# A hybrid streaming encoder layer on eight cores: TensorE without its two rows of twelve products of ones around the first token sums

## The chip, the cores and the metric

One Trainium2 chip, all eight NeuronCores of it, four to a die. The time is that of one launch in microseconds on the device, of the slowest core. Three executions of the kernel before gave 681.93, 682.6 and 684.41 us; the median is 682.6 us.

## The reference

One inference step of a one-layer encoder over 1024 prompt frames of width 1024 and 32 frames of a running stream that has 128 cached positions:

```python
h = rms_norm(x, lp['g_mix'])
z = h @ lp['w_in']
rq, rk, rv, rg, dq, dk, dv, ga, gb = jnp.split(z, SPLIT_IDX, axis=-1)
...
branch_a = o_r @ lp['w_ret_br']        # retention, 4 heads, keys of 128, values of 256
...
branch_b = o_d @ lp['w_da_br']         # differential attention, 4 heads, 2 maps each
m = jax.nn.sigmoid(ga) * branch_a + jax.nn.sigmoid(gb) * branch_b
x = x + m @ lp['w_out']
...
x = x + (jax.nn.silu(cg) * cv) @ lp['w_down']
x = x + jax.nn.sigmoid(rms_norm(x, lp['g_ple']) @ lp['w_ple_gate']) * (ple @ lp['w_ple'])
```

All values are float32. The part that matters here is the first line: `rms_norm` divides each token's 1024 features by the root of their mean square, and every projection of that token needs the result.

## The kernel before, in words

**Who does what.** Each core owns 128 prompt tokens and four running ones; it also computes what it needs of the seven other blocks of 128 tokens (the "past" tiles). "Own" tokens are kept with features on the partitions, 162 columns of them (32 running, 2 before the block, 128 of it), as `xo` and, normed and multiplied by the gain, as `ho`. The weights stream through the four slots of `wbuf` in the order of `STREAM` (line 58); SyncE issues their loads (lines 375 to 402), each when its slot has come free.

**The start.** On SyncE's queue stand the load of `xo` (line 377), the four parts of the first weights `rk` (381), three past tiles `xt` (383), a part of the constants (385), four more past tiles, then the next weights. GpSimd's queue loads the first part of the constants (413), which holds the gains.

- VectorE fills `ones`, a 128x128 tile of 1.0 (1257). ScalarE loads its table.
- When `xo` has landed, ScalarE squares one half of it (914), VectorE the other (1263), and VectorE adds the halves to `sq_half` (1265).
- TensorE multiplies `ones` into `sq_half` in four products that accumulate (551 and 552): every partition then holds the sum over all features. These are the first token sums.
- ScalarE takes the root (917). VectorE waits for the constants (1267), makes two small products (1268, 1269), then the reciprocal (1272), then `ho` in eight steps, one for each of the eight feature tiles (1274).
- TensorE's `blocks(0, "rk")` (566) multiplies the `rk` weights into `ho` in 32 products of 162 columns: four blocks of 128 features, eight products each. The first block waits for each `ho` in turn (`ho_done`, k + 1).
- TensorE then does the past tiles against the same weights (`project`, 594). Weights and tiles are split beforehand in a high and a low part, by ScalarE (`w_hi` 1023, `xs_hi` 1039), VectorE (`w_lo` 1287) and GpSimd (`xs_lo` 422); each product becomes three of 512 columns. Then follow the token sums of the first tiles (`token_squares(0)`, 557), more tiles and blocks in the order of `STEPS` (line 102), and, inside the step of the second weights, `token_squares(1)`, which waits for VectorE's summed squares of all tiles (`sqt_done`, 1296).

**Behind it** come the product of keys and tokens (`u`), the retention's new values, the attention, the gates, both branches, the output projection, the ConvFFN and the last gate: from about 205 us on all of it is one stream of TensorE work with the other engines beside it.

**The rows of ones.** TensorE's program begins with these lines; `mm` is line 525, to which the profile books nearly all products:

```python
            pe.wait_ge(S["ones_done"], 1)

            for _ in range(WARM_UP):
                mm(ps[:, 0, 0:P], ones[:, :], ones[:, :], True, True)
            pe.wait_ge(S["sqo_done"], 1)
            for k in range(KT // 2):
                last = mm(ps[:, 7, 0:QW], ones[:, :], sq_half[:, k, :], k == 0, k == KT // 2 - 1)
            last.then_inc(S["ssq_b_done"], 1)
            for _ in range(WARM_UP):
                mm(ps[:, 0, 0:P], ones[:, :], ones[:, :], True, True)
```

The loops are lines 548 and 554. Their results go to bank 0 of PSUM and are read by nobody; the first real product into that bank overwrites them. A product of float32 shows in the profile as two instructions, so a row of twelve shows as x24, the four sums as x8, the 32 products of `blocks` as x64.

Of the kernel before, what the change touches and what calls it, by code (L numbers as in the profile page):

```python
# [104 lines left out]

PAST_ITEMS = [n for n, (_, t) in enumerate(ITEMS) if t < OWN]
HALF = KT // 2
WARM_UP = 12
HALVES = 2 * len(PAST_ITEMS)
X_RING = 3  # L110
LAST_PAST = max(n for n, (_, t) in enumerate(ITEMS) if t < OWN)
# [64 lines left out]
def kernel_program(nc, t):  # L176
    with ExitStack() as ctx:
# [345 lines left out]
        def _(pe):  # L523
            def mm(out, lhs, rhs, start, stop):
                return pe.matmul(out, lhs, rhs, start=start, stop=stop)  # L525
# [21 lines left out]

            for _ in range(WARM_UP):
                mm(ps[:, 0, 0:P], ones[:, :], ones[:, :], True, True)
# [3 lines left out]
# [3 lines that stand above are left out]
# [1204 lines left out]
```

## Time and profile before

| what | value |
|---|---|
| median of three runs | 682.6 us (681.93 to 684.41) |
| the profiled execution's own time | 682.53 us |
| its span on the slowest core (core 4) | 680.8 us |
| spans of cores 0 to 7 | 680.4, 674.3, 679.7, 676.0, 680.8, 674.5, 675.5, 676.9 us |
| mean granted TensorE clock, cores 0 to 7 | 0.949, 0.955, 0.952, 0.952, 0.951, 0.953, 0.953, 0.954 |
| TensorE busy on core 4 | 663.4 us, 97% of the span |
| VectorE, ScalarE, GpSimd busy | 50%, 34%, 15% |

The span runs from the first to the last instruction of a core; the launch took 1.7 us more than the slowest span. The granted clock is given in parts of 2.4 GHz: 1.00 is 2.4 GHz, 0.50 is 1.2 GHz. Times in a timeline are from the start of that core's span.

### The profile page before, as it was taken

The numbers are of one execution on the slowest core, as the hardware profiler recorded it, in microseconds if no ns is written. First come the engines' busy times: TensorE is split into PE (matmuls) and PEld (weight loads), VectorE is DVE, ScalarE is ACT, GpSimd is POOL, SyncE is SP. The second block draws the span as 40 slices with busy tenths as digits, with TensorE's granted clock in tenths as the row PEclk, the third lists the DMA queues.
The fourth block names the chain that finished last, engine by engine and source line by source line (L and its number), as shares of the span: only waits on it lengthen the run. The fifth ranks groups of instructions, "written<-read, shape, count | busy, mean of one in ns | idle before, by whom it ended". The sixth has DMA issues, their size and how long they took to land.

```text
span 680.8 us, 10982 instructions; the slowest of 8 cores (674.3 to 680.8 us)
## 1 busy us (share of the span) xinstructions
PE 663.4 (97%) x4454; PEld 608.0 (89%) x4454; DVE 337.2 (50%) x662; ACT 232.8 (34%) x604; POOL 101.7 (15%) x155
## 2 busy tenths in 40 slices
PE   8999999999999999799999999999999999999997
PEld 8897898889877888798778799999999999999997
DVE  5776654866599521017778771211322356554113
ACT  3643525546375452012343443611000233231011
POOL 0566403540343000011000000000000100000000
PEclk9888888888899999899999998999999999999999
DMA  8923003004312710931344530004478788887892
GB/s 248 334 92 124 25 7 124 16 6 124 124 47 97 236 42 1 294 122 79 124 159 151 172 138 1 2 14 143 160 259 292 267 293 273 289 270 231 290 313 117
DMA packets 15698, 103.81 MB, mean 152 GB/s; under 512 B 1826, under 2 KB 2370, under 8 KB 7200
## 3 DMA queue, kind: packets, MB, share of 16 engines
q1 hardware_dynamic: 14112, 96.39, 42.1%
q0 software_dynamic: 1536, 6.73, 2.9%
q8 instruction: 35, 0.57, 0.3%
q14 instruction: 15, 0.12, 0.1%
HBM read 100.19 MB, written 2.92 MB: 151 GB/s over the span
## 4 chain that ended last, share of the span: by engine, by line
PE 92%; DVE 3%; DMA 3%; ACT 1%; issue 1%; DVEq 0%
PE ps L525 89%; DMA wbuf<-in_w 2%; PE ps L628 1%; DVE turned L1362 1%; DMA xo<-in_x_e 1%; PE ps L590 1%; DVE rot L1361 1%; PE ps L759 1%; DVE z L1337 1%; PE ps L765 0%; ACT sq_z L956 0%; DVE turned L1366 0%; DVE xr L1588 0%; DVE sq_own L1263 0%; DVE sq_half L1265 0%
## 5 line engine op out<-in xcount | busy, mean ns | idle before, releaser
L525 PE MATMUL ps<-ho,wbuf 128*128 128x136 f32 (+1 forms) x1024 | 141.3, 301 | 4.4 <-DMA wbuf<-in_w 3.9
L525 PEld LDWEIGHTS ps<-ho,wbuf 128*128 128x128 f32 x1024 | 137.4, 202 | 5.2 <-DMA wbuf<-in_w 4.2
L525 PE MATMUL ps<-xn,wbuf 128*128 128x136 f32 x832 | 97.0, 279 | 0.0
L525 PEld LDWEIGHTS ps<-xn,wbuf 128*128 128x128 f32 x832 | 96.7, 190 | 0.0
L422 POOL TENSOR_TENSOR xs_lo<-xt,xs_hi 128x512 fp32r<-128x512 f32 x42 | 62.5, 1497 | 132.9 <-ACT xs_hi L1039 132.8
L525 PE MATMUL ps<-w_hi,xs_hi 128*128 128x512 f32 x168 | 72.9, 434 | 0.0
L525 PE MATMUL ps<-w_hi,xs_lo 128*128 128x512 f32 x168 | 70.8, 421 | 0.0
L525 PE MATMUL ps<-w_lo_dk,xs_hi 128*128 128x512 f32 x112 | 46.7, 417 | 0.0
L525 PEld LDWEIGHTS ps<-w_hi,xs_lo 128*128 128x128 f32 x168 | 35.2, 210 | 7.5
L525 PEld LDWEIGHTS ps<-w_hi,xs_hi 128*128 128x128 f32 x168 | 35.2, 210 | 6.8
L525 PE MATMUL ps<-hid,wbuf 128*128 128x136 f32 x352 | 40.9, 279 | 0.0
L525 PEld LDWEIGHTS ps<-hid,wbuf 128*128 128x128 f32 x352 | 40.8, 190 | 0.0
L525 PE MATMUL ps<-a_t,x_hi 128*128 128x272 f32 (+1 forms) x128 | 38.8, 303 | 1.5 <-ACT a_e L1141 1.5
L525 PE MATMUL ps<-a_t,x_lo 128*128 128x272 f32 (+1 forms) x128 | 37.4, 292 | 0.0
L525 PE MATMUL ps<-a_low,x_hi 128*128 128x272 f32 (+1 forms) x128 | 37.4, 292 | 0.0
L1231 ACT ACTIVATE cv<-u,cst 128x134 f32<-128x134 f32 x44 | 19.5, 491 | 46.2 <-DVE u L1553 46.2
L1039 ACT ACTIVATE xs_hi<-xt 128x512 fp32r<-128x512 f32 x42 | 26.1, 631 | 22.4 <-PE ps L525 22.2
L956 ACT ACTIVATE sq_z<-ps,st 128x128 f32<-128x128 f32 x56 | 19.8, 366 | 33.7 <-PE ps L525 33.7
L525 PE MATMUL ps<-k_t,q_t 128*128 128x512 f32 (+1 forms) x80 | 30.3, 525 | 0.7 <-ACT inv_b L1113 0.7
L525 PEld LDWEIGHTS ps<-k_t,q_t 128*128 128x128 f32 x80 | 14.5, 189 | 16.4 <-issue 15.4
L1561 DVE SCALAR_TENSOR_TENSOR cv<-u,cst,cv 128x134 f32<-128x134 f32 x88 | 27.3, 350 | 0.8
L525 PEld LDWEIGHTS ps<-w_lo_dk,xs_hi 128*128 128x128 f32 x112 | 23.0, 206 | 4.3
(254 smaller groups left out, 1080.4 us busy)
## 6 DMA issues: line engine op xcount, KB each, us to landing
wbuf<-in_w SPq DMA_DIRECT2D x55, 1024.0 KB, 5.2
wbuf<-in_w SPq DMA_DIRECT2D x7, 2048.0 KB, 10.0
wbuf<-in_w SPq DMA_DIRECT2D x16, 704.0 KB, 5.3
xt<-in_x_past SPq DMA_DIRECT2D x7, 512.0 KB, 15.8
wbuf<-in_w SPq DMA_DIRECT2D x4, 512.0 KB, 9.9
x_rows<-in_x_rows SPq DMA_DIRECT2D x1, 2048.0 KB, 9.5
cst<-in_cst POOLq DMA_DIRECT2D x1, 2023.5 KB, 9.9
x_rows<-in_x_rows SPq DMA_DIRECT2D x1, 1536.0 KB, 9.8
```

The source lines that it names most:

```text
L422: pool.tensor_tensor(lo[:, :, :], xt[:, tile, half * HALF:(half + 1) * HALF, :], hi[:, :, :].bitcast(F32), ALU.subtract).then_inc(S["xsl_d ...
L525: return pe.matmul(out, lhs, rhs, start=start, stop=stop)
L590: last = pe.transpose(ps[0:r, bank, m * P:(m + 1) * P], fm[:, f % 2, m, tile_cols(tile)], ident)
L628: last = pe.transpose(ps[:, 3 + j % 2, m * P:m * P + r], src[0:r, m * P:(m + 1) * P], ident[0:r, 0:r])
L759: pe.transpose(out[:, E:QW], e_own[:, map_slot(h, 0), (b + 1) * P:(b + 2) * P], ident)
L956: last = act.activation(sq_z[0:r, cut], src[:, cut], ACT.Square, scale=token_scale, accum_out=st[0:r, 64 + 4 * (j % 2) + m:65 + 4 * (j % 2 ...
L1039: act.activation(x_ring[j % X_RING][0][:, :, :], xt[:, tile, half * HALF:(half + 1) * HALF, :], ACT.Copy).then_inc(S["xsh_done"], 1)
L1231: act.activation(cv[:, g % 3, half, 2:Q], u[:, g % 3, half, 2:Q], ACT.Identity, bias=col("conv_b", j), scale=col("conv_w", 4 * FT + j)).th ...
L1337: dve.tensor_tensor(src.rearrange("p (m n) -> p m n", m=4), ps[0:r, n % 3, :].rearrange("p (m n) -> p m n", m=4), st[0:r, b:b + 4].unsquee ...
L1361: dve.tensor_tensor(r4, s4[:, :, ::-1, :], crossing, ALU.mult)
L1362: out = dve.tensor_tensor(dst.rearrange("p (m n) -> p m n", m=4), src.rearrange("p (m n) -> p m n", m=4), bc(table[:, 0, :], 4), ALU.mult)
L1561: last = dve.scalar_tensor_tensor(v, u[:, g % 3, half, tap:Q - 2 + tap], col("conv_w", tap * 2 * FT + 2 * g + half), v, ALU.mult, ALU.add)
```

## The change

The constant that sets the length of both rows becomes zero, so that both loops emit nothing. The wait for `ones_done` ahead of them stays, as do the four sums, and no other engine's program changes.

```diff
-WARM_UP = 12
+WARM_UP = 0
```

## Rows read from the trace of the kernel before

**Rows 1.** The page: busy time of each engine, and the chain that ended last, by engine.
```profile
PE 663.4 (97%) x4454; PEld 608.0 (89%) x4454; DVE 337.2 (50%) x662; ACT 232.8 (34%) x604; POOL 101.7 (15%) x155
...
PE 92%; DVE 3%; DMA 3%; ACT 1%; issue 1%; DVEq 0%
```

**Rows 2.** Timeline of core 4, to 26 us: start, duration, engine, line, what, count.
```profile
1.67 5.19 PEld L525 LDWEIGHTS ps<-ones 128*128 128x128 f32 x24 [1.67 <-DVE ones L1257]
...
7.68 0.83 DVE L1265 TENSOR_TENSOR sq_half<-sq_own 128x648 f32<-128x648 f32 x1
8.57 1.13 PEld L525 LDWEIGHTS ps<-sq_half,ones 128*128 128x128 f32 x8 [1.70 <-DVE sq_half L1265]
...
9.64 2.78 PEld L525 LDWEIGHTS ps<-ones 128*128 128x128 f32 x24
...
11.61 2.48 DVE L1274 SCALAR_TENSOR_TENSOR ho<-xo,cst,inv_b 128x162 f32<-128x162 f32 x8
...
12.46 9.31 PE L525 MATMUL ps<-ho,wbuf 128*128 128x162 f32 x64
...
18.64 3.95 DVE L1287 SCALAR_TENSOR_TENSOR w_lo_rk<-wbuf,cst,w_hi 128x512 fp32r<-128x512 f32 x4 [0.76 <-ACT w_hi L1023]
...
21.77 0.53 PE L525 MATMUL ps<-w_hi,xs_hi 128*128 128x512 f32 x1
...
25.02 0.43 PE L525 MATMUL ps<-w_hi,xs_hi 128*128 128x512 f32 x1
```

**Rows 3.** Timeline of core 0, to 14 us.
```profile
1.68 4.38 PEld L525 LDWEIGHTS ps<-ones 128*128 128x128 f32 x24 [1.68 <-DVE ones L1257]
...
8.01 0.40 ACT L917 ACTIVATE inv_b<-ps,eps 128x162 f32<-128x162 f32 x1 [2.42 <-PE ps L525]
...
9.68 0.17 DVE L1268 TENSOR_SCALAR cst<-cst 128x2 f32<-128x2 f32 x1 [3.13 <-DMA cst<-in_cst]
...
11.02 2.48 DVE L1274 SCALAR_TENSOR_TENSOR ho<-xo,cst,inv_b 128x162 f32<-128x162 f32 x8
...
11.56 9.35 PE L525 MATMUL ps<-ho,wbuf 128*128 128x162 f32 x64 [0.91 <-DVE ho L1274]
```

**Rows 4.** Timeline of core 5: the first row of ones.
```profile
1.68 4.16 PEld L525 LDWEIGHTS ps<-ones 128*128 128x128 f32 x24 [1.68 <-DVE ones L1257]
```

**Rows 5.** Timeline of core 7: the first token sums.
```profile
7.15 1.41 PEld L525 LDWEIGHTS ps<-sq_half,ones 128*128 128x128 f32 x8 [0.28 <-DVE sq_half L1265]
```

**Rows 6.** Core 4 by stretches: length, PE busy (count), granted clock, DMA share, GB/s.
```profile
3.60:4.60 1.00, 1.00 (x6) 1.00 0.89 272
...
19.00:20.00 1.00, 1.00 (x9) 0.96 0.88 272
20.00:21.00 1.00, 1.00 (x8) 0.81 0.90 340
```

**Rows 7.** Core 4, chain that ended last: 24 products of 512 columns, at two clocks.
```profile
131.37 6.30 PE ps L525 x24
...
216.40 5.56 PE ps L525 x24
```

**Rows 8.** Timeline of core 4: token scales and the second token sums.
```profile
36.36 0.16 DVE L1303 RECIPROCAL st<-st 128x1 f32<-128x1 f32 x1 [4.60 <-ACT st L999]
...
52.59 1.20 PE L525 MATMUL ps<-ones,sq_t 128*128 128x1 f32 x8 [1.40 <-issue]
```

**Rows 9.** Core 3 by stretches, right behind the same pause; columns as in rows 6.
```profile
52.00:54.00 2.00, 2.00 (x9) 0.50 0.95 401
```

**Rows 10.** Core 4: its longest wait for weights, and a stretch behind it.
```profile
PE ps L525 <- DMA wbuf<-in_w: 3.9, 1, 3.9
...
285.00:290.00 5.00, 5.00 (x29) 0.73 0.95 351
```

**Rows 11.** Core 5: the same wait, and its span and clock.
```profile
PE ps L525 <- DMA wbuf<-in_w: 1.4, 1, 1.4
...
core 5: 674.5 us, clock 0.953
```

## The prediction

> **What bounds the kernel now.** I read the page first: TensorE is busy 97% of the span and makes 92% of the chain that ended last [rows 1]. So time that TensorE loses early comes back only where it would have waited for something else anyway. Then I read the timeline of the slowest core up to the first past tile, and the same stretch of other cores, since the two rows stand at the very start and the cores differ there.
>
> On core 4 [rows 2] the first row of ones fills the wait for the tokens: its last weight load ends at 6.86 us, `sq_half` is ready at 8.51. So the row itself delays nothing. The second row follows the sums at 9.64 and its loads end at 12.42; the first `ho` (one eighth of 2.48 us behind 11.61) is ready at 11.92, and `blocks` starts at 12.46, right behind the row. On core 0, where the row was over earlier, `blocks` starts at 11.56 after waiting for `ho`, ready at 11.33, so 0.23 us lie between `ho` and the product [rows 3]. Core 4 could then have started at 11.92 + 0.23 = 12.15: the second row costs it 0.31 us.
>
> What the rows do beside that is seen in their pace. The 24 loads of the first row take 5.19 us, those of the second 2.78, for the same instruction [rows 2]. With the last load (about 0.33 and 0.19 us) taken off, that is 0.211 and 0.113 us per load, a ratio of 1.88: the first row ran at the lower level of the clock (1.2 GHz), the second at the upper (2.4). The granted clock reads 1.00 in the first row too [rows 6]; for this stretch I go by the pace. Core 5's first row takes 4.16 us and core 0's 4.38 [rows 3, 4], so they contain the rise: 4.16 - 0.19 = 3.97 us for 23 steps is 14 slow ones, the rise 3.0 us behind the first product; for core 0, 3.4. Core 7 still runs about two of its eight loads of the sums slowly (1.41 us against core 4's 1.13), a rise about 6.1 us after the first product [rows 2, 5]. The five others rise between the end of their first row and their sums, 5.2 to at most 6.9 us after it [rows 2]. So some 3.0 to 6.9 us of TensorE work at half speed stands at the start of every core, and today all of it falls on the ones.
>
> **The change part by part.**
>
> 1. *The first row goes.* Nothing waits for it: 0 directly. The four sums now meet the lower clock. Core 4's eight loads take 1.13 us, so seven steps of 0.134; at 1.88 times that, each of the eight costs 0.118 more: **+0.94 us** to the end of the sums. Behind it stands one chain: root, reciprocal, `ho`. Core 4's `ho` is then ready at 12.86 and `blocks` starts at 13.09.
>
> 2. *The second row goes.* `blocks` is free at once; against 12.46 the start is **+0.63 us** on core 4, which contains the 0.31 that the row cost. On core 0 the sums are covered: VectorE waited for the constants until 9.68 while the root was done at 8.41 [rows 3]; 0.94 later it is 9.35, still in time, so **0** there.
>
> 3. *`blocks` starts slowly.* This is the large term. Of a stretch T at the lower clock, 1 - 1/1.88 = 0.47 is lost. The first eight products are also held to VectorE's 0.31 us per `ho`; two instructions per `ho` at the slow pace take longer than that, so it covers next to nothing. T is bounded by what the trace shows of a start from rest: 3.0 (core 5) to 6.9 us (the latest possible on core 4), so 1.4 to 3.2 us. The mean over the eight cores is about 5.0; I take 4.7, a little less, since the sums are now 2 us of work that ends only 2.4 us before `blocks`: **+2.2 us**.
>
> 4. *The limit at 0.81.* On core 4 the granted clock falls from 1.00 to 0.81 at about 19.8 us, 7.3 us after `blocks` began [rows 2, 6]. At 0.81 24 products of 512 columns take 6.30 us, at 1.00 5.56 [rows 7], 13% more. If the fall keeps its distance from the start of `blocks`, some 2.2 us of full-speed work slip behind it, at most at 0.81's full ratio of 1.23: +0.5. If it keeps its distance from the first products of data at the upper clock, 4.7 us at the lower clock (worth 2.5 us of work at full speed) come ahead of it in addition: -0.3 to -0.6. I take **0**, between ends that nearly cancel.
>
> A rule bears on this: the Trainium skill, TensorE: Matmul & The Clock Gate, Part 1, says of a die's peak-current limiter that operands of all ones do not trip it. By it the rows of ones played no part in the fall and their removal alone would not put it off; the sum would stay at the first of the two ends, 0.5 us higher. The trace alone does not decide between them.
>
> 5. *What hides behind TensorE.* At 21.77 the past tiles begin; their first twelve products need the first four low weights, and the next twelve, from 25.02, the other four, which VectorE ends at 22.59 [rows 2]. VectorE starts them up to 0.94 us later, TensorE needs them 2.8 us later: slack of 2.4 us and more stays. The next pause of TensorE, 1.40 us before 52.59, looks like a cover, but is none: it ends with VectorE's summed squares, and that chain began at 36.36 when VectorE was released by the first token scales, which wait for TensorE's sums ahead of them [rows 8]. It moves as a whole. The same holds for the weights that are late at about 280 us [rows 10]: their slot comes free by TensorE's own progress. So the delay reaches the end at **full price**. The engine queues: 48 instructions of TensorE less, none issued, no DMA moved.
>
> **Sum.** Core 4: 0.63 + 2.2 = +2.8; core 0, 0.4 us shorter today: +2.2. The slowest of them comes to about +2.7 over the profiled 682.53, so 685.2; against the median of 682.6, 0.1 higher, **685.3 us**, 0.4% slower. A difference of 0.5%, 3.4 us, is about what a measurement of this kernel can tell from no change, so this forecast lies within it, on the slow side.
>
> **The rivals.**
>
> A. *Forecast*: each core pays its start from rest in `blocks`. With T from 3.0 to 6.9 us and 0 to 0.63 for the start, ±0.5 for the limit: 683.7 to 686.7. For it: the pace in the first rows of all eight cores. Chance 0.56.
>
> B. *The sums bring the clock up.* They are the first matrix work and end 2.4 us before `blocks`; if that is enough in most cores, `blocks` runs slowly for only 1 to 2 us, or not at all: 0.63 + 0.5 to 0.9, less on cores like 0: 683.2 to 684.1, say 683.8. Against it: core 5, the fastest, needed 3.0 us of unbroken products. Chance 0.17.
>
> C. *Slower by more: a second fall of the clock is drawn.* Behind the pause at 51 us core 3 runs at 0.50 [rows 9] and core 4 does not; behind the wait at 280 core 4's stretch has a mean of 0.73 [rows 10]. That mean of 0.73 over 5 us is 1.35 us of clock lost; core 3's 2 us at 0.50 in place of 0.81 are 0.8 at the least. I price a fall at 1.3. Core 4, today's slowest, missed the first of them; with the start moved by some 3 us the moment of the pause meets the clock otherwise. It decides where a core that is slowest anyway draws it on top of a late rise: 2.8 to 3.8 plus 1.3 plus the limit's 0.5, so 687.2 to 688.2, say 687.4. Chance 0.19.
>
> D. *Faster: the late weights come in time.* At about 280 us core 4 waits 3.9 us for weights and then runs slowly, core 5 waits 1.4 and does not; core 5's span is 674.5 [rows 10, 11]. The start from rest differs by up to 1.8 us between cores (a T of 3.0 against 6.9, at 0.47), so it may spread the loads that the cores ask for at that point. If the slow cores waited 1.4 us like core 5, they would save 2.5 us of wait and the 1.35 of clock: 680.8 - 3.9 + 2.7 + the launch's 1.7 = 681.3; the far end is core 5's own span, 674.5 + 2.7 + 1.7 = 678.9. It decides once the saving passes the 2.7 on every slow core. Against it: the cores start their products at different moments today too, by the spread of the same rise, and the wait is there. Chance 0.08.
>
> That the change does not do what it says is excluded by the code: both loops run over the constant.
>
> **How the numbers follow.** The time is A's, 685.3. The range of 8 in 10: D is left out (0.08), of C the upper half (0.09), and a little of B: **683.0 to 687.4**. Slower by over 0.5% means over 686.0: C with 0.19 and the upper part of A, 0.09: 0.28. Faster by over 0.5% means under 679.2, D's far end only: 0.02. The rest, 0.70, lies within 0.5%.
>
> **What would show it.** In the changed kernel's timeline: the sums start where `sq_half` lets them, and their eight loads take about 2.1 us instead of 1.13; `blocks` starts near 13.1 on core 4 (or as much behind its `ho`), its loads step by about 0.25 us or more for 3 to 7 us and then by half of that; x64 takes about 11.5 us instead of 9.3; the past tiles begin near 24.5. VectorE's low weights stand ready before it. The pause before the second token sums is still 1.4 us, now about 3 us later, and every later mark of TensorE on a core with the same falls of the clock is shifted by the same 2 to 3 us. I would be wrong if the loads of `blocks` step fast from the beginning (B), if the shift has shrunk by 60 us (a cover that I did not see), or if the fall to 0.81 comes 10 us or more later or earlier against `blocks`.

## The result and the profile after

The changed kernel took 685.87 us (median of 10 executions, 685.20 to 687.15) against 682.88 us of the kernel before on the same chips (10, 681.09 to 698.49). On this chip single executions fall into another state of the clock; one of each ten did (698.49 and 685.20), and the ratio leaves both out. It is **1.0047, interval 1.0032 to 1.0062**: slower by 3.0 us. That is within the 0.5% that the prediction called about what can be told from no change, but the interval lies clear of 1. The instructions differ in TensorE's 24 products less and in nothing else.

The page's first lines and its chain by engine, of the kernel after (slowest core 2; its own time was 685.82, 1.8 over its span):

```profile
span 684.0 us, 10887 instructions; the slowest of 8 cores (677.8 to 684.0 us)
...
PE 659.1 (96%) x4406; PEld 603.5 (88%) x4406; DVE 335.8 (49%) x662; ACT 233.0 (34%) x604; POOL 101.4 (15%) x155
...
PE 92%; DVE 3%; DMA 3%; issue 1%; ACT 1%; DVEq 0%; POOLq 0%
```

TensorE is still the chain [rows 1]. The busy sum of the slowest core even fell, by 4.3 us (core 4 before, core 2 after), as some 8 us of ones went [rows 2] and about half of that came back in slower products. Busy time is no measure of this change; the place in the chain is.

The timeline of core 2, up to the first past tile, answers to [rows 2, 3]:

```profile
8.22 2.12 PEld L525 LDWEIGHTS ps<-sq_half,ones 128*128 128x128 f32 x8 [8.22 <-issue]
...
10.78 0.40 ACT L917 ACTIVATE inv_b<-ps,eps 128x162 f32<-128x162 f32 x1 [3.64 <-PE ps L525]
...
11.46 0.17 DVE L1268 TENSOR_SCALAR cst<-cst 128x2 f32<-128x2 f32 x1 [3.36 <-DMA cst<-in_cst]
...
12.80 2.47 DVE L1274 SCALAR_TENSOR_TENSOR ho<-xo,cst,inv_b 128x162 f32<-128x162 f32 x8
13.31 12.02 PEld L525 LDWEIGHTS ps<-ho,wbuf 128*128 128x128 f32 x64 [2.97 <-issue]
13.34 12.27 PE L525 MATMUL ps<-ho,wbuf 128*128 128x162 f32 x64 [2.59 <-DVE ho L1274]
...
19.65 3.93 DVE L1287 SCALAR_TENSOR_TENSOR w_lo_rk<-wbuf,cst,w_hi 128x512 fp32r<-128x512 f32 x4 [0.76 <-ACT w_hi L1023]
...
25.44 0.31 PE L525 MATMUL ps<-st,ones 128*128 128x2 f32 x2
...
25.61 0.53 PE L525 MATMUL ps<-w_hi,xs_hi 128*128 128x512 f32 x1
```

The sums' eight loads take 2.12 us on all eight cores; before they took 1.13 on six [rows 2] and 1.15 and 1.41 on cores 3 and 7. `ho` starts 4.20 us behind the first load of the sums where no constants are late, against 3.04 before. Then TensorE stands for 2.2 us (2.59 here, where the constants came late), and x64 takes 12.27 us against 9.31: on the eight cores 10.92 to 12.27, before 9.04 to 9.63. The last low weights are done at 23.58, 2.0 us before TensorE turns to the past tiles.

The same core by stretches (columns as in rows 6, VectorE, ScalarE and GpSimd between PEld and the clock) shows the slow part by its count, and the later falls by the clock:

```profile
13.00:14.00 1.00, 0.66 (x2) 0.69 (x3) 1.00 (x4) 0.00 (x0) 0.00 (x0) 1.00 1.11 422
18.00:19.00 1.00, 1.00 (x5) 1.00 (x5) 0.89 (x2) 1.00 (x3) 0.43 (x1) 1.00 0.99 328
22.00:23.00 1.00, 1.00 (x10) 1.00 (x9) 1.00 (x3) 0.74 (x2) 0.00 (x0) 1.00 0.97 309
23.00:24.00 1.00, 1.00 (x9) 1.00 (x8) 1.00 (x2) 0.00 (x0) 0.00 (x0) 0.85 1.04 348
24.00:25.00 1.00, 1.00 (x8) 1.00 (x7) 0.91 (x3) 0.00 (x0) 0.00 (x0) 0.81 1.04 360
...
285.00:290.00 5.00, 3.48 (x13) 3.48 (x14) 0.00 (x0) 0.00 (x0) 0.00 (x0) 0.53 1.00 297
```

At 18 to 19 us five loads and five products pass in 1 us, at 22 to 23 nine and ten: same instructions, granted clock 1.00 in both rows. As in the first row of ones, the lower level stands in the pace and not in the granted clock. Read so, in stretches of 0.5 us, the slow part of `blocks` lasts 3.5 to 5.8 us, on average 4.6.

For a mark that needs no reading of paces I take the start of the two small products of `st` and `ones` behind `blocks`: on average 20.65 us before and 23.54 after, **+2.89**. The mean of the eight spans went from 677.3 to 680.4, **+3.2**. What the start lost was not given back. The chain of core 2 at the next pause and at the weights, answering to [rows 8, 10]:

```profile
55.03 1.41 issue
56.45 1.20 PE ps L525 x8
...
275.04 11.44 DMA wbuf<-in_w
286.52 18.75 PE ps L525 x96
```

The pause is 1.41 us, as on core 4 before, and its end comes 3.86 us later than there. The wait for weights is there too, 3.7 us on this core. Of TensorE's waits (us in total, times, longest) that line on core 0 and on core 1 of the same kernel:

```profile
PE ps L525 <- DMA wbuf<-in_w: 1.6, 1, 1.6
...
PE ps L525 <- DMA wbuf<-in_w: 3.8, 1, 3.8
```

That two cores side by side differ so is taken up below.

### The profile page after: what moved, and what is told of

Its sections match the earlier page's. It is cut to its first block, busy times and chain, and to the rows that moved or that the text cites. A ratio compares the mean times of both kernels' runs of the same rounds, so it can differ in the third digit from the quotient of the medians.

```text
span 684.0 us, 10887 instructions; the slowest of 8 cores (677.8 to 684.0 us)
## 1 busy us (share of the span) xinstructions
PE 659.1 (96%) x4406; PEld 603.5 (88%) x4406; DVE 335.8 (49%) x662; ACT 233.0 (34%) x604; POOL 101.4 (15%) x155
## 4 chain that ended last, share of the span: by engine, by line
PE 92%; DVE 3%; DMA 3%; issue 1%; ACT 1%; DVEq 0%; POOLq 0%
PE ps L525 88%; DMA wbuf<-in_w 2%; DMA cst<-in_cst 1%; PE ps L628 1%; DVE turned L1362 1%; PE ps L590 1%; DVE rot L1361 1%; PE ps L759 1%; DVE z L1337 1%; PE ps L765 0%; ACT sq_z L956 0%; DVE turned L1366 0%; DVE inv_b L1272 0%; DVE xr L1588 0%; DVE st L1332 0%
## 5 line engine op out<-in xcount | busy, mean ns | idle before, releaser
L525 PE MATMUL ps<-ho,wbuf 128*128 128x136 f32 (+1 forms) x1024 | 145.3, 306 | 6.8 <-DMA wbuf<-in_w 3.7
L525 PEld LDWEIGHTS ps<-ho,wbuf 128*128 128x128 f32 x1024 | 141.3, 206 | 8.0 <-DMA wbuf<-in_w 4.0
```

## The experiments

All kernels come from the kernel before. Where a diff shows FIRST_ROW and SECOND_ROW, the constant of the two loops (lines 548 and 554) is divided into these two. Three chips were used, one for e1 to e4, one for e5 to e8, one for e9 to e12; I call them A, B and C. On A and C most cores never fell to 0.81 and took about 660 us; on B all fell to it, as above. So beside the ratio I compare the mean span of all cores with the same granted clock (over 0.98 on A and C, 0.945 to 0.957 on B) over all executions: 660.53 ± 0.14 us for the kernel before on A, 677.66 on B (two sets), 660.46 ± 0.16 on C. ± is the standard error with every core counted as independent, so the true one may be larger. "Mark" is the distance from the first of the sums to the mark above, mean of the eight cores of one profile: 13.20 in the kernel before, 16.13 in the changed one. Four profiles of kernels whose start is the same (before, e5, e9, e10) give 13.20, 13.47, 12.83 and 13.16, so a mark alone tells no difference under some 0.6 us. On A and C the clock does not fall to 0.81 inside `blocks`, and x64 with both rows is 9.00 to 9.16 us there; set against e9 and e10, a mark of these chips shows up to 0.4 us more than against the 13.20.

**e1: first row alone.**

```diff
-WARM_UP = 12
+FIRST_ROW, SECOND_ROW = 12, 0
```

> First row of twelve kept, second row gone. Theory (start from rest): the first row takes the whole slow stretch, so the sums step at 0.134 us per load and blocks runs fast from its first product; TensorE then pauses about 2.2 us between sums and blocks, and since core 0 of the kernel before had a pause of 0.9 us there without a fall, I expect none here. blocks starts 0.3 us earlier on cores where the second row held it up. Time 682.3 to 682.9, ratio to before 0.9995 to 1.000. Rival (the second row holds the clock up): blocks starts at the slow pace in most cores, x64 takes 11 to 12 us instead of 9.3, and the time is that of the changed kernel, ratio about 1.004.

Ratio 1.0028 (1.0008 to 1.0049), spans +0.65 ± 0.3, mark 14.31. In the timeline of its core 0 the sums are fast and `blocks` is slow:

```profile
7.73 1.13 PEld L525 LDWEIGHTS ps<-sq_half,ones 128*128 128x128 f32 x8 [0.86 <-DVE sq_half L1265]
...
11.30 12.07 PE L525 MATMUL ps<-ho,wbuf 128*128 128x162 f32 x64 [2.20 <-DVE ho L1274]
```

And by stretches the granted clock says so itself:

```profile
7.00:9.00 2.00, 1.43 (x9) 1.13 (x8) 0.91 (x3) 0.00 (x0) 0.00 (x0) 1.00 1.11 297
9.00:11.00 2.00, 0.10 (x1) 0.00 (x0) 1.40 (x2) 0.40 (x1) 0.00 (x0) 0.90 0.87 299
11.00:13.00 2.00, 1.70 (x6) 1.73 (x7) 2.00 (x8) 0.00 (x0) 0.00 (x0) 0.50 1.05 324
...
18.00:20.00 2.00, 2.00 (x16) 2.00 (x16) 1.24 (x3) 2.00 (x4) 2.00 (x2) 1.00 0.92 310
```

Seven of eight cores fell to 0.50, the lower level, around the pause that opens where the second row stood (2.20 to 2.53 us; x64 10.59 to 12.07): four of them in it, two 0.4 and 1.1 us into `blocks`, and core 7 already 0.6 us into its sums. The eighth, core 1, had a pause of 2.47 us and kept 1.00 (x64 9.16). So not every such pause drops the clock. My theory, that so short a pause costs nothing, fell; the rival's reading holds, though the ratio is not its 1.004, since the slow stretch is shorter than from rest: **the second row holds the clock that the first has raised**.

**e2: second row alone.**

```diff
-WARM_UP = 12
+FIRST_ROW, SECOND_ROW = 0, 12
```

> First row gone, second row of twelve kept. Theory: the sums run slowly (eight loads in 2.12 us instead of 1.13), then the row of ones runs slowly until the clock rises some 3 to 7 us after the first sum; it fills the pause but ends up to 2.6 us after ho is ready (24 loads of 0.211 us are 5.1 us against a pause of 2.2). blocks starts at 14 to 16 us instead of 12.5 and nearly all of it is fast. The mark at which the two small products behind blocks start (20.65 us in the mean over cores before, 23.54 changed) comes at 23.5 to 24.5. Ratio 1.004 to 1.006: not better than without any row. Rival (a row of ones of any place does the work): ratio 1.000 to 1.001.

Ratio 1.0033 (1.0007 to 1.0058), spans +1.51 ± 0.3, mark 14.60. Timeline of core 0:

```profile
6.84 2.12 PEld L525 LDWEIGHTS ps<-sq_half,ones 128*128 128x128 f32 x8 [6.84 <-issue]
...
8.89 3.63 PEld L525 LDWEIGHTS ps<-ones 128*128 128x128 f32 x24
...
11.04 2.47 DVE L1274 SCALAR_TENSOR_TENSOR ho<-xo,cst,inv_b 128x162 f32<-128x162 f32 x8
12.45 8.86 PEld L525 LDWEIGHTS ps<-ho,wbuf 128*128 128x128 f32 x64
12.55 9.00 PE L525 MATMUL ps<-ho,wbuf 128*128 128x162 f32 x64
```

The sums are slow, the row runs slowly in part (3.63 us against 2.78; 3.30 to 3.94 on the eight cores), and `blocks` is fast from its first product on all eight cores. The sums and the row together bring the clock up; what remains is the price of the slow sums and a row that outlasts `ho`. The loss is smaller than I had expected (ratio 1.004 to 1.006, the two small products at 23.5 to 24.5 us; they came at 22.1): the row's loads were slow for about 2 us and not for its whole length.

**e3: a delay and nothing else.** The second row doubled, so `blocks` starts late at the upper clock.

```diff
-WARM_UP = 12
+FIRST_ROW, SECOND_ROW = 12, 24
```

> First row of twelve, second row of twenty-four: a pure delay of blocks by twelve products at the upper clock, 24 x 0.113 = 2.7 us, no slow stretch in it (the sums and blocks fast). Theory (any early delay of TensorE passes to the end in full): the mark behind blocks moves by 2.7 to 23.3 in the mean, and the end by 2.4 to 3.0 us, ratio 1.0035 to 1.0045, like the changed kernel. Rival (part of an early delay is covered later, and the changed kernel loses by the clock itself, for instance by later falls): ratio under 1.002. For the fall to 0.81: if it follows the first products of data, it comes 2.7 us later than before and at the same distance (7.4 us in the mean) behind the start of blocks; if it follows the work of ones too, it stays at about 19 us.

No ratio; spans +2.34 ± 0.39, mark 15.44, 2.2 more than the 13.20 and 2.3 to 2.6 more than e9 and e10. x64 is 9.00 us on every core. A delay put in at 9 us comes out at the end in full, within these 0.4 us: no cover behind it is seen.

**e4: no first row, five products in the pause.**

```diff
-WARM_UP = 12
+FIRST_ROW, SECOND_ROW = 0, 5
```

> First row gone, second row of five products that fills the pause between sums and blocks without outlasting it (10 loads of 0.211 us = 2.1 us). Theory: what counts is the time that TensorE has been at work without a break; here it counts from the first sum, 4.5 us ahead of blocks, so on average only 0 to 2 us of the slow stretch are left for blocks and the sums still pay 0.94. Mark behind blocks at 21.8 to 22.6 in the mean, ratio 1.0015 to 1.003. Rival (rest is counted differently, the clock rises only when blocks itself has run for several us): the mark stays at 23.5, ratio 1.0045.

Ratio 1.0004 (0.9983 to 1.0026), spans +0.96 ± 0.25, mark 13.87. Core 0:

```profile
10.82 2.06 PEld L525 LDWEIGHTS ps<-ones 128*128 128x128 f32 x10
...
13.49 9.16 PE L525 MATMUL ps<-ho,wbuf 128*128 128x162 f32 x64 [0.42 <-DVE ho L1274]
```

Five products instead of 24, and `blocks` runs at 9.16 to 9.77: better than the theory, which left 0 to 2 us of slow stretch for it (ratio 1.0015 to 1.003). So the 2.2 us of `blocks` in the changed kernel are the price of the open pause behind slow sums, not of the missing first row as such; what the first row adds is the fast sums.

**e5: the kernel before again**, unchanged, as a measure of the noise on B.

> The kernel before, unchanged, beside itself: ratio 0.999 to 1.001. It gives a trace of it on the chip that runs the others of this call. Theory and rival alike expect blocks at the fast pace (x64 in 9.0 to 9.4 us) and the two small products behind blocks at 20.2 to 20.7 us in the mean over cores.

Spans 677.85 ± 0.42 against 677.44 ± 0.45 of the kernel before beside it; mark 13.47. No ratio here or in e6 to e8.

**e6: the changed kernel again.**

```diff
-WARM_UP = 12
+WARM_UP = 0
```

> The changed kernel, beside the others. Theory (start from rest, passed on in full): sums in 2.12 us, x64 in 11.0 to 12.3 us, the mark behind blocks 2.9 us later than in the kernel before, the mean span of cores 2.3 to 3.2 us longer, ratio 1.0035 to 1.005. Rival (the loss depends on the fall to 0.81 that the first chip showed at 18 to 24 us): on a chip without that fall the ratio would be under 1.002.

Spans +3.3 ± 0.5, mark 16.13, x64 10.80 to 12.20: the result above again, on B. The rival was not tested here, as B has the fall to 0.81. The fall to 0.81, core 1 of e5 and then core 1 of e6 by stretches:

```profile
17.00:18.00 1.00, 1.00 (x10) 1.00 (x9) 0.86 (x2) 1.00 (x3) 0.47 (x1) 0.99 0.92 330
18.00:19.00 1.00, 1.00 (x8) 1.00 (x8) 0.39 (x1) 1.00 (x2) 1.00 (x2) 0.81 0.98 320
```

```profile
20.00:21.00 1.00, 1.00 (x9) 1.00 (x8) 1.00 (x2) 1.00 (x2) 0.53 (x1) 0.88 1.09 373
21.00:22.00 1.00, 1.00 (x8) 1.00 (x7) 1.00 (x3) 0.49 (x2) 0.00 (x0) 0.81 0.93 315
```

Over the cores it came at about 18.0 and 21.1 us.

**e7: second row of ten**, so that it ends before `ho`.

```diff
-WARM_UP = 12
+FIRST_ROW, SECOND_ROW = 12, 10
```

> First row twelve, second ten: the row ends 0.2 us before ho is ready where the sums ran fast, instead of 0.3 us after it. Theory (after the run with the first row alone, where blocks began at the fast pace or fell to the slow one in seven cores of eight behind a pause of 2.2 us): the second row is there to leave no pause, and a pause of 0.2 us is none. blocks x64 9.0 to 9.4 us, start 0.3 us earlier on most cores, ratio 0.9995. Rival (any pause there is enough): x64 over 10 us on several cores, ratio 1.001 or more.

Spans −0.4 ± 0.5, mark 13.19 against e5's 13.47: neither tells a gain from nothing. The single cores do: with no delay of their own they start `blocks` 3.57 to 3.58 us behind the first of the sums (cores 0, 3, 4 and 7), in e5 3.88 to 3.89 (cores 3, 4, 5 and 7). That is the 0.31 us that I had read as the row's cost on core 4. What is left of it behind `blocks` is seen on C, under e12.

**e8: ones in two further pauses**: ten in the second row, five ahead of `token_squares(1)`, eight ahead of the product that waits for the second `rv` weights at about 280 us.

```diff
-WARM_UP = 12
+FIRST_ROW, SECOND_ROW = 12, 10
...
+                        pe.wait_ge(S["lam_cp"], 1)
+                        for _ in range(5):
+                            mm(ps[:, 4, 0:P], ones[:, :], ones[:, :], True, True)
                         token_squares(1)
-                        pe.wait_ge(S["lam_cp"], 1)
...
                 if i:
+                    for _ in range(8):
+                        mm(ps[:, 7, 0:P], ones[:, :], ones[:, :], True, True)
                     blocks(len(GROUPS) + i, f"rv{i}")
```

The ones go to bank 4, so the wait for `lam_cp`, which guards that bank, moves ahead of them. No run parts this move from the five products.

> As the run before, with five products of ones more in the pause ahead of the second token sums (about 50 us) and eight more in the wait for the second value weights (265 to 285 us). Theory (a pause of 3 us and more is followed by about 3 us at 1.2 GHz, which rows of ones can prevent): cores that waited 3 to 4 us for those weights wait under 2.2 us behind the row, and keep 1.00; at 50 us the pause is cut by 1.1 to 1.4 us and fewer cores fall. The slowest core gains 1.3 to 2.6 us, mean span of cores 1 to 2 us shorter than the kernel before, ratio 0.996 to 0.998. Rival (the rows only lengthen TensorE's work where the wait is short): mean span within 0.5 us of the kernel before, ratio 1.000 to 1.001, the falls still there.

Spans −1.3 ± 0.4; against e7, which has the same start, −0.9 ± 0.45. Timeline of its core 2 at the former pause, then the same stretch of core 2 in e5 and in e8:

```profile
50.03 1.50 PE L525 MATMUL ps<-ones 128*128 128x128 f32 x10
51.55 1.23 PE L525 MATMUL ps<-ones,sq_t 128*128 128x1 f32 x8
```

```profile
50.00:55.00 5.00, 3.60 (x19) 3.11 (x18) 2.51 (x9) 1.72 (x4) 0.00 (x0) 0.68 0.76 246
```

```profile
50.00:55.00 5.00, 4.98 (x31) 4.50 (x30) 2.53 (x9) 1.78 (x4) 0.01 (x1) 0.81 0.70 187
```

The clock keeps its 0.81 on all eight cores; in e5 all eight fell to 0.50 for a part, in e7 six.

**e9 and e10: the two pauses one by one**, with rows of twelve as before. e9:

```diff
                 if i:
+                    for _ in range(8):
+                        mm(ps[:, 7, 0:P], ones[:, :], ones[:, :], True, True)
                     blocks(len(GROUPS) + i, f"rv{i}")
```

e10:

```diff
+                        pe.wait_ge(S["lam_cp"], 1)
+                        for _ in range(5):
+                            mm(ps[:, 4, 0:P], ones[:, :], ones[:, :], True, True)
                         token_squares(1)
-                        pe.wait_ge(S["lam_cp"], 1)
```

> Both first rows as in the kernel before, and only the eight products of ones in the wait for the second value weights. Theory (each pause of TensorE of over 3 us draws a stretch at 1.2 GHz, a row of ones in it prevents it): the cores that waited 3 to 4 us there wait under 2.2 behind the row and keep 1.00, the slowest core gains 1.3 us, the mean core 0.3 to 0.8, since some cores draw no fall there today; ratio 0.998 to 0.9995. Rival (the row is paid by the cores with a short wait, nothing won): mean span 0 to 0.7 us longer.

> Both first rows as before, and only the five products of ones in the pause ahead of the second token sums. Theory: at a granted clock of 0.81 the row (1.4 us) fills the pause of 1.4 us, and the falls to 0.50 behind it are gone on every core: 0.8 to 1.3 us gained on each core that fell (all but one or two), ratio 0.998 to 0.999. On a core at 1.00 the pause is 3.8 us and 1.1 us of it are filled; there the fall stays and nothing is gained. Rival: those falls cost nothing, since the products behind them wait for other engines; no core gains.

e9: ratio 0.998 (0.9964 to 0.9995); spans only −0.18 ± 0.2, but the slower core of each two neighbours 661.40 against 661.97. Core 3's wait and the two stretches from 280 us on:

```profile
280.00:285.00 5.00, 3.84 (x32) 3.65 (x31) 0.00 (x0) 0.81 (x2) 0.00 (x0) 1.00 0.98 306
285.00:290.00 5.00, 5.00 (x39) 5.00 (x38) 0.00 (x0) 0.44 (x1) 0.00 (x0) 1.00 0.99 331
```

It waits and no fall follows; TensorE's waits for weights, where there are any, are 0.6 to 1.3 us; in e10, which leaves that place alone, 0.9 to 3.1. One core without a fall proves little, since in e10 seven of eight had none either. Over all profiles it is clear: in the eleven without the row, 30 of 86 cores fell below their level between 265 and 295 us; in e8, e9 and e12, which have it, none of 22 (two cores each of e5 and e8, at 0.81 throughout, left out). The length of the wait alone does not decide it: core 2 of e5 fell behind 2.0 us, core 1 of e6 kept 1.00 behind 3.3. What that is worth in time is less clear, for the slower cores of e10, which has no such row, are shorter too (661.46).

e10: ratio 0.9994 (0.997 to 1.0017), spans −0.68 ± 0.28. At the full clock that pause is 3.8 us, and five products fill too little of it: of eight cores two kept 1.00, six fell, core 0 among them:

```profile
50.00:55.00 5.00, 5.00 (x18) 4.36 (x18) 2.60 (x6) 1.38 (x3) 1.36 (x1) 0.50 0.49 200
```

With six falls left, the shorter spans are not explained by falls avoided; their cause stays open.

**e11: e3 again on C**, to see whether doubled ones bring the fall to 0.81 earlier.

```diff
-WARM_UP = 12
+FIRST_ROW, SECOND_ROW = 12, 24
```

> The pure delay of blocks by 2.7 us at the upper clock once more, for the fall to 0.81, which did not come on the chip of the first run. If the fall follows the first products of data, it stands as far behind the start of blocks as in the kernel before (6.5 to 7.5 us in the mean), so 2.7 us later on the clock of the core. If the work of ones counts too, it comes at the same moment as before (17.5 to 19.5 us), at 4 to 5 us behind blocks. Ratio 1.0035 to 1.0045 in both cases.

Spans +2.35 ± 0.4 at the full clock and +1.7 ± 0.6 at 0.95; mark 15.64 (2.5 to 2.8 more than e9 and e10); no ratio. Four cores did fall to 0.81, but the granted clock is 1.00 on all of them until 45 us; in e9, whose second row is half as long, two did, and as late. So it does not answer the question.

**e12: e8 again on C.**

```diff
-WARM_UP = 12
+FIRST_ROW, SECOND_ROW = 12, 10
...
+                        pe.wait_ge(S["lam_cp"], 1)
+                        for _ in range(5):
...
-                        pe.wait_ge(S["lam_cp"], 1)
...
+                    for _ in range(8):
```

> The version with a second row of ten, five products ahead of the second sums and eight in the wait for weights, once more, for a ratio on a less disturbed chip. Theory: the single parts add up, 0.4 us from the shorter row, what the two runs above give: slowest core 1.5 to 3 us shorter, ratio 0.996 to 0.998. Rival (the gains hang on the chip of the last call): ratio 0.999 to 1.001.

**Ratio 0.9983 (0.9969 to 0.9997)**, spans −0.66 ± 0.2, the slower of neighbours 660.76 against 661.97; waits for weights of at most 1.2 us and no fall behind them. At 50 us all eight cores fall, so those five products prevent nothing here. The ratio lies between what the theory (0.996 to 0.998) and the rival (0.999 to 1.001) expected. This version beats the kernel before by 0.17%, by little more than its uncertainty; with the changed kernel's 1.0047, measured on another chip, I estimate some 0.6% against that one.

The shorter second row can be read here. Core 1 of e9 (second row of twelve), then core 1 of e12 (ten):

```profile
7.00 1.13 PEld L525 LDWEIGHTS ps<-sq_half,ones 128*128 128x128 f32 x8 [0.85 <-DVE sq_half L1267]
...
10.89 9.00 PE L525 MATMUL ps<-ho,wbuf 128*128 128x162 f32 x64
```

```profile
7.57 1.13 PEld L525 LDWEIGHTS ps<-sq_half,ones 128*128 128x128 f32 x8 [0.70 <-DVE sq_half L1269]
...
11.15 9.16 PE L525 MATMUL ps<-ho,wbuf 128*128 128x162 f32 x64
```

`blocks` starts 3.58 us behind the sums in place of 3.89, but takes 9.16 us in place of 9.00, as its first products now go at the pace of `ho`. Of the 0.31 us half is left: the mark lies 12.57 behind the sums against 12.72.

## Why the prediction came out as it did

The forecast was 685.3 us with a ratio of 1.004; measured were 685.87 and 1.0047. By its steps:

1. *The first row goes.* +0.94 expected, +0.99 measured in the loads (2.12 for 1.13). What counts is the start of `ho`, and that came 1.16 us later behind the sums (4.20 for 3.04): this term was 0.2 too small. That none of the eight rose during the sums was expected too.
2. *The second row goes.* The start of `blocks` moved from 11.50 to 12.16 on average, +0.66. Measured from the first of the sums, seven cores start after 4.70 us, where undelayed cores started after 3.89: +0.81 where I had +0.63, by the 0.2 of step 1. The 0 for cores like 0 was not tried, as core 0's constants came in time in the changed kernel's profile. The row's own cost of 0.31 us at the start of `blocks` is there (e7, e12), but only half of it is left behind `blocks`. And I gave this row no other part than that cost; e1 shows the missing one: it holds the clock over 2.2 us. Had only the second row been removed, my account would have said a gain of 0.3 where e1 measured a loss, 0.65 ± 0.3 in the spans and 0.28% in the ratio. In the changed kernel this did not matter, as nothing had raised the clock yet.
3. *`blocks` starts slowly.* T taken as 4.7, measured 4.6 on average (3.5 to 5.8, within 3.0 to 6.9): 0.47 of it is 2.2 us. x64 rose from 9.32 to 11.56 on average, +2.24. I had excused the low T with the sums being work ahead of it; e4 shows how close they come: with five products in the pause the rise happens before `blocks` or early in it, without them 3.5 to 5.8 us into it. This was rival B's condition, and an open pause of 2.2 us kept it from coming true.
4. *The limit at 0.81.* Taken 0. The fall moved from 18.95 to 22.25 us on average (result) and from 18.0 to 21.1 (e5, e6), on average about as far as the mark, so about as much work lies ahead of it and 0 came near the truth. The two ends behind the 0 are not what happened. From the start of `blocks` the fall stands 7.5 us off before and 10.1 after; from its first fast products 7.5 and 5.5. And neither end could be right core by core, for the fall is not a matter of the core alone. It comes to two neighbours within 0.25 us of each other, in all pairs of these four profiles, though their `blocks` start up to 1.8 us apart. After the change cores 2 and 3 fall at 23.2 and 23.4 us; core 3, to be read beside core 2 above (`blocks` at 13.34, 0.85 in the same stretch):

```profile
11.54 11.21 PE L525 MATMUL ps<-ho,wbuf 128*128 128x162 f32 x64 [2.20 <-DVE ho L1274]
...
23.00:24.00 1.00, 1.00 (x5) 0.82 (x5) 0.12 (x1) 1.00 (x3) 0.17 (x1) 0.89 1.03 373
```

The executions on A, B and C say the same: wherever a core's mean clock was 0.95, its neighbour's was too, and the other pair of that die could be above 0.98. So the 0 was luck in part. The Trainium skill, TensorE: Matmul & The Clock Gate, Part 1, says that operands of all ones do not trip the limiter. No run here shows that: the fall came 2.6 us later behind the start of `blocks` once the ones were gone, but the slow stretch of `blocks` came in their place, and e3 and e11 had no fall near that point. The +0.5 that I attached to the rule did not come.
5. *Full price to the end.* +2.89 at the mark, +3.2 in the mean of the spans, and e3 and e11 with 2.2 to 2.8 in and 2.3 to 2.35 ± 0.4 out. The low weights had 2.0 us to spare, the pause at 51 us moved as a whole. By the terms as measured, 0.81 and 2.24, an undelayed core pays 3.05 us; the forecast had 2.8 for it and 2.7 for the slowest.

**The rivals.** A came true. B did not: e4 shows what it would have needed. C's second falls were drawn and came no more often: at 51 us five of eight cores fell before and one after (on B eight in e5, four in e6), at 280 us three before and three after. The slowest core was among the three both times (0.73 over 285 to 290 before; after 0.53, and 0.78 in the next 5 us, which is longer). D failed for a reason that I could have read before: the wait at 280 us goes by neighbours. Of the cores (0,1), (2,3), (4,5), (6,7) one waited 1.1 to 1.7 us, the other 3.1 to 4.1, in the kernel before and in the changed one: before 3.3/1.2, 3.1/1.6, 3.9/1.4, 1.1/3.1; after 1.6/3.8, 3.7/1.7, 1.6/3.3, 4.1/1.7. In e6 the two groups lie closer, 1.1 to 2.3 and 3.0 to 3.9. Who of two loses changed with the kernel, not that one does, and the slowest core was one that lost in both profiles: the mean span of the losers is 679.5 before and 682.5 after, the others' 675.1 and 678.3, so +3.1 and +3.2. Why one of two waits longer no run tests. It is luck of the case that the sum made on core 4 could be set against core 2.

What stays open: what the fall to 0.81 depends on beyond that neighbours share it, why most cores of chips A and C never had it, and what made e10 shorter.

## What to carry to other kernels

Read TensorE's clock at the start of a kernel from the pace of equal loads, and split "warm-up" products into those that raise the clock and those that bridge a pause: here five products between the sums and `blocks` recovered 2.2 of the 2.9 us that all 24 are worth. A bridge should fill its pause and not outlast it; ending just before the data is ready instead of just behind it was worth 0.15 us here (e12 against e9). A row of eight in the wait for weights kept the clock up on every core that had it; the gain in time, 0.17 to 0.2% in e12 and e9, is hardly more than its uncertainty. Work that TensorE lost in its first 20 us came out at the end at full price within 0.4 us, as TensorE bounds all that follows. So sum such a loss along the chain and not in the busy time.

## What the runs showed that was not expected

- An open pause of 2.20 to 2.53 us behind 1.4 us of fast sums went with a fall of the clock to 1.2 GHz on six of eight cores (e1; a seventh fell before it), while the 1.41-us pause at 51 us did so on one of eight in the changed kernel and on five of eight before.
- The first row does not make the sums fast on every core: on core 5 of e10 and of e11 it was over 2.5 and 2.3 us ahead of them, the clock was at 0.50 when they began, and their loads took 2.12 us as without the row.
- The granted clock shows the lower level behind a pause (0.50 in e1) but reads 1.00 in the slow stretch from rest.
- Of two neighbouring cores that load 2 MB of weights for the step at about 280 us, one waits 1.1 to 1.7 us, the other 3 to 4. Eight products of ones before that wait left the clock up on all 22 cores looked at.
- The fall to 0.81 between 17.3 and 23.4 us came on all cores in the profiles of the result and of e5 and e6, always on both of two neighbours at once; on A and C most cores never fell to it, and their spans are 17 us shorter with the same kernel (660.5 against 677.7).
